# First heads' queries in two column ranges, keys loaded in the block in front

**Profiler page.** The page is one execution under the profiler, slowest core; times in us unless marked ns, Lnnn a source line. Parts: engine busy times, 40 slices in busy tenths (PEclk is TensorE's granted clock), DMA queues, the critical chain, the costliest instruction groups (busy, mean ns, idle before and its releaser), DMA issues. The chain is left out here.

```text
span 4118.9 us, 39706 instructions
## 1 busy us (share of the span) xinstructions
PE 3681.9 (89%) x14504; PEld 2462.0 (60%) x14504; DVE 2343.7 (57%) x4183; ACT 1485.5 (36%) x3057; POOL 1236.9 (30%) x844
## 2 busy tenths in 40 slices
PE   8888898999999999799777777777789998999999
PEld 6755586788788778443232232232257666677887
DVE  3673353677925373467777777777641763355361
ACT  1133244443232453144444444444431554333221
POOL 0012252344410014133333333333321222243443
PEclk9999999999989999899999999999999999999999
DMA  3211131224612222499999999999941211122222
GB/s 119 77 41 67 57 132 52 72 92 174 271 51 103 88 91 101 168 415 421 421 416 421 421 407 421 421 405 421 421 165 63 77 52 57 62 82 82 103 92 82
DMA packets 113966, 791.04 MB, mean 192 GB/s; under 512 B 13360, under 2 KB 13680, under 8 KB 22128
## 3 DMA queue, kind: packets, MB, share of 16 engines
q0 software_dynamic: 73728, 536.90, 31.5%
q1 hardware_dynamic: 40048, 251.63, 17.1%
HBM read 786.38 MB, written 2.10 MB: 191 GB/s over the span
## 5 line engine op out<-in xcount | busy, mean ns | idle before, releaser
L2852 PE MATMUL bank<-arena 128*128 128x512 f32 x1984 | 965.8, 614 | 264.7 <-ACT arena L2900 244.8
L965 PE MATMUL bank<-rounded,weights_hi 128*128 128x512 f32 (+1 forms) x2248 | 877.2, 390 | 43.1 <-DVE rounded L1049 16.0
L915 POOL TENSOR_TENSOR weights_lo<-weight_ring,weights_hi 128x1024 fp32r<-128x1024 f32 (+3 forms) x245 | 566.6, 2313 | 1109.0 <-ACT weights_hi L987 1108.8
L966 PE MATMUL bank<-rounded,weights_hi 128*128 128x512 f32 (+1 forms) x2248 | 868.3, 386 | 0.0
L967 PE MATMUL bank<-rounded,weights_lo 128*128 128x512 f32 (+1 forms) x2248 | 868.3, 386 | 0.0
L2852 PEld LDWEIGHTS bank<-arena 128*128 128x128 f32 x1984 | 348.3, 191 | 848.9 <-issue 828.3
L2944 DVE SCALAR_TENSOR_TENSOR arena<-arena,bank 128x1024 f32<-128x1024 f32 x512 | 624.6, 1221 | 341.2 <-DMA arena<-in_experts,arena 338.4
L2931 POOL DMA_INDIRECT arena<-in_experts,arena x512 | 480.7, 939 | 877.0 <-PE bank L2852 711.1
L987 ACT ACTIVATE weights_hi<-weight_ring 128x1024 fp32r<-128x1024 f32 (+3 forms) x297 | 299.1, 1007 | 947.8 <-PE bank L967 940.9
L965 PEld LDWEIGHTS bank<-rounded,weights_hi 128*128 128x128 f32 x2248 | 424.2, 189 | 147.9 <-issue 19.4
L967 PEld LDWEIGHTS bank<-rounded,weights_lo 128*128 128x128 f32 x2248 | 424.1, 189 | 85.9
(11 more groups left out here) (437 smaller groups left out, 4293.7 us busy)
## 6 DMA issues: line engine op xcount, KB each, us to landing
arena<-in_w_ada SPq DMA_DIRECT2D x48, 512.0 KB, 8.1
weight_ring<-in_w_up SPq DMA_DIRECT2D x22, 1024.0 KB, 5.0
weight_ring<-in_w_down SPq DMA_DIRECT2D x8, 1408.0 KB, 6.1
weight_ring<-in_w_ga SPq DMA_DIRECT2D x8, 1024.0 KB, 4.9
weight_ring<-in_w_gb SPq DMA_DIRECT2D x8, 1024.0 KB, 4.9
weight_ring<-in_w_q SPq DMA_DIRECT2D x8, 1024.0 KB, 9.1
arena<-in_experts,arena POOLq DMA_INDIRECT x512, 15.2
weight_ring<-in_w_mlp1a SPq DMA_DIRECT2D x8, 1024.0 KB, 4.8
```

The costliest lines, as they stand in the source:

```text
L915: eng.tensor_tensor(lo, raw(m), hi.bitcast(F32), ALU.subtract).then_inc(s.lo_made.sem, 1)
L965: pe.matmul(bank(n)[:, 0:p.n], hi[:, k - k0, :], x.hi(k), start=first, stop=False)
L966: pe.matmul(bank(n)[:, 0:p.n], hi[:, k - k0, :], x.lo(k), start=False, stop=False)
L2852: mm = pe.matmul(total[:, half * T:(half + 1) * T], diag[:, j, :], rows[:, j, D + half * T:D + (half + 1) * T], start=i % SLOTS == 0, stop ...
```

**Old kernel.**

| what | us |
|---|---|
| time before, median of 3 (lowest, highest) | 4124.14 (4122.24, 4129.01) |
| profiled execution: time, span | 4120.71, 4118.9 |
| busy in the span: TensorE, VectorE, ScalarE, GpSimd | 3681.9, 2343.7, 1485.5, 1236.9 |
| third slab of `w_q` asked for, at | 1698.05 |
| first and last gather asked for, at | 1711.0, 3013.1 |
| first dot product on VectorE, at | 1726.16 |

**Computes.**

```python
def chunk(xc):                       # 128 tokens at a time
    q = (xc @ w_q).reshape(PEER_CHUNK, PEER_HEADS, 2, PEER_HALF)
    s1 = jnp.einsum('thd,hnd->thn', q[:, :, 0], sub_keys_1)
    s2 = jnp.einsum('thd,hnd->thn', q[:, :, 1], sub_keys_2)
    v1, i1 = lax.top_k(s1, PEER_TOPK)
    v2, i2 = lax.top_k(s2, PEER_TOPK)
    ...                              # the 16 best of the 256 sums: idx, top_s
    g = jax.nn.softmax(top_s, axis=-1)
    u_sel = jnp.take(expert_u, idx, axis=0)
    act = jax.nn.gelu(jnp.einsum('thkd,td->thk', u_sel, xc))
    v_sel = jnp.take(expert_v, idx, axis=0)
    return jnp.einsum('thk,thkd->td', g * act, v_sel)
```

**Change tried.** The first tile's tokens (128 of 512 columns) of the first four query tiles are made ahead of everything else in the block, with the scores of each of the two heads behind them; after the tokens are turned, the other 384 columns of these four tiles follow in products of their own, with their weights loaded into TensorE again. ScalarE copies the two parts out separately. The keys and a small table (`iota`) are loaded at the end of the block in front, when five of the eight tiles of its last linear are copied out and one more. The three VectorE operations that make the modulation's factors (`gains`) move from the end of that block to a place behind a tile of its `w2_ry` linear.

```diff
-    ] + second_mixer(..., s.convolved.at(2 * FF_TILES)), dve_end=gains,
+    output_begun = s.tiles + 5 * DT + 1
+    ] + second_mixer(..., s.convolved.at(2 * FF_TILES), gains), sync_end=lambda sync: load_keys(s, sync, output_begun),
...
     def behind_ry(dve, step, t):
         if t == 0:
             conv_r(dve, step, RT - 1)
+        if t == 1:
+            gains(dve)
...
+    first_columns = lambda t: P if t < 2 * FIRST_HEADS else 0
...
         @block.sync
         def _(sync):
-            sync.dma_start(keys.rearrange("p c n -> p (c n)"), s.I["keys"]).then_inc(s.loaded.sem, 16)
-            sync.dma_start(choice.iota, s.I["iota"]).then_inc(s.iota_loaded.sem, 16)
...
+            def first_products(t):
+                wait_for_weights(t)
+                if t >= 2:
+                    pe.wait_ge(first_taken.sem, first_taken.at(t - 1))
+                for k in range(DT):
+                    mm = pe.matmul(s.ps[t % 2][:, 0:P], weights(t, k), n[:, k, 0:P], start=k == 0, stop=k == DT - 1)
+                mm.then_inc(first_made.sem, 1)
...
-                    mm = pe.matmul(s.ps[t % 2][:], w[:, k, t % 2 * P:(t % 2 + 1) * P], n[:, k, :], start=k == 0, stop=k == DT - 1)
+                    mm = pe.matmul(s.ps[t % 2][:, begin:T], weights(t, k), n[:, k, begin:T], start=k == 0, stop=k == DT - 1)
...
+            for c in range(FIRST_HEADS):
+                first_products(2 * c)
+                first_products(2 * c + 1)
+                if c == 0:
+                    pe.wait_ge(s.loaded.sem, s.loaded.at(16))
+                scores(c)
             turn_tokens(0)
-            pe.wait_ge(s.loaded.sem, s.loaded.at(16))
-            made = 0
-            for c in range(FIRST_HEADS):
-                until = 2 * DT * (c + 1) + 2
-                products(range(made, until))
-                made = until
-                scores(c)
+            made = 2 * DT * FIRST_HEADS + 2
+            products(range(made))
...
+            def take_first(t):
+                act.wait_ge(first_made.sem, first_made.at(t + 1))
+                act.activation(q[:, t, 0:P], s.ps[t % 2][:, 0:P], ACT.Copy).then_inc(first_taken.sem, 1)
...
+            for t in range(2 * FIRST_HEADS):
+                take_first(t)
             for c in range(FIRST_HEADS):
                 take(2 * c)
-                if c:
-                    choice.exp(act, c - 1)
+                choice.exp(act, c)
                 take(2 * c + 1)
-            choice.exp(act, FIRST_HEADS - 1)
...
+def load_keys(s, sync, output_begun):
+    sync.wait_ge(s.evac_done.sem, output_begun)
+    sync.dma_start(s.arena[:, 24 * T:28 * T], s.I["keys"]).then_inc(s.loaded.sem, 16)
+    sync.dma_start(Choice(s, s.arena[:, 68 * T:70 * T]).iota, s.I["iota"]).then_inc(s.iota_loaded.sem, 16)
```

More of the change, by code:

```diff
@@ L2333, in conv_glu @@
         part("w2_ax", s.n_split, store(lambda t: s.ax[:, t, :]), seam=Seam(s, "w_down", ln3, norm_mix)),
-    ] + second_mixer(s, s.act_tiles + 2 * FF_TILES + DT, s.tiles + 2 * DT, s.convolved.at(2 * FF_TILES)), dve_end=gains,
+    ] + second_mixer(s, s.act_tiles + 2 * FF_TILES + DT, s.tiles + 2 * DT, s.convolved.at(2 * FF_TILES), gains), sync_end=lambda sync: load_keys(s, sync, output_begun),
         ending=Seam(s, "w2_o", RowNorm(s, s.x, s.n, False, 1, s.col("norm_ffn"), None, None, (tile(63), tile(64)))))
@@ L2405, in build @@
     s.gates_ready = Counter(nc, "gates_ready")
+    s.first_queries = [Counter(nc, "first_queries_" + n) for n in ("made", "taken")]
     s.convolved, s.opened = Counter(nc, "convolved"), Counter(nc, "opened")
@@ L2418, in build, with second_inputs @@
         stage(s)
-def second_inputs(s, taken0, made0, convolved0):
+def second_inputs(s, taken0, made0, convolved0, gains):
     v = s.view
@@ L2598, in recurrence, with second_mixer @@
     ]
-def second_mixer(s, taken0, made0, convolved0):
+def second_mixer(s, taken0, made0, convolved0, gains):
     v = s.view
-    inputs = second_inputs(s, taken0, made0, convolved0)
+    inputs = second_inputs(s, taken0, made0, convolved0, gains)
     ga, gb, beside_out_a, gates = recurrence(s, taken0 + DT + 2 * RT, convolved0)
@@ L2782, in experts @@
     choice = Choice(s, s.arena[:, 68 * T:70 * T])
+    first_made, first_taken = s.first_queries
+    first_columns = lambda t: P if t < 2 * FIRST_HEADS else 0
     gate_final, combined, turned, used_pe = s.gate_final, s.combined, s.turned, s.used_pe
@@ L2811, in _, with weights, wait_for_weights @@
         def _(pe):
+            def weights(t, k):
+                w = s.ring[:, (first + t // 2) % RING, 0:kt * width].rearrange("p (k n) -> p k n", k=kt)
+                return w[:, k, t % 2 * P:(t % 2 + 1) * P]
+            def wait_for_weights(t):
+                if t % 2 == 0:
+                    slab = first + t // 2
+                    pe.wait_ge(s.slab_ready[slab % RING], (slab // RING + 1) * 16)
+            def first_products(t):
[5 more added lines that the diff above has]
+                mm.then_inc(first_made.sem, 1)
             def products(count):
@@ L2814, in products @@
                     t, k = divmod(m, DT)
-                    slab = first + t // 2
+                    begin = first_columns(t)
                     if k == 0:
[L2817 to L2820, removed]
-                    mm = pe.matmul(s.ps[t % 2][:], w[:, k, t % 2 * P:(t % 2 + 1) * P], n[:, k, :], start=k == 0, stop=k == DT - 1)
+                        if t < 2:
+                            pe.wait_ge(first_taken.sem, first_taken.at(2 * FIRST_HEADS - 1 + t))
+                        else:
+                            pe.wait_ge(s.evac_done.sem, tile0 + t - 1)
+                        if t >= 2 * FIRST_HEADS:
+                            wait_for_weights(t)
+                    mm = pe.matmul(s.ps[t % 2][:, begin:T], weights(t, k), n[:, k, begin:T], start=k == 0, stop=k == DT - 1)
                     if k == DT - 1:
@@ L2836, in scores @@
                 a, h = divmod(c, PEER_H)
-                if a == 0:
+                if c < FIRST_HEADS:
+                    pe.wait_ge(first_taken.sem, first_taken.at(2 * h + 2))
+                elif a == 0:
                     pe.wait_ge(s.evac_done.sem, tile0 + 2 * h + 2)
@@ L2886, in _ @@
             step = Chain(act, s.act_chain)
+            def take_first(t):
+                act.wait_ge(first_made.sem, first_made.at(t + 1))
+                act.activation(q[:, t, 0:P], s.ps[t % 2][:, 0:P], ACT.Copy).then_inc(first_taken.sem, 1)
             def take(t):
+                begin = first_columns(t)
                 act.wait_ge(s.units_done.sem, unit0 + t + 1)
-                act.activation(q[:, t, :], s.ps[t % 2], ACT.Copy).then_inc(s.evac_done.sem, 1)
+                act.activation(q[:, t, begin:T], s.ps[t % 2][:, begin:T], ACT.Copy).then_inc(s.evac_done.sem, 1)
             def weigh(i):
@@ L2998, in experts @@
     s.banked.passed(GROUPS)
+    for c in s.first_queries:
+        c.passed(2 * FIRST_HEADS)
     for c in (combined, turned, s.tokens_ready, s.tile_added):
```

**Outcome.** About level: a run takes 0.48% less time than it did.

| | before | after |
|---|---|---|
| median, us (lowest, highest; 5 runs each) | 4122.81 (4122.24, 4129.01) | 4103.76 (4100.40, 4108.84) |
| ratio of after to before | | 0.9952, 95% interval 0.9937 to 0.9966 |
| profiled execution, span, us | 4118.9 | 4102.0 |

The kernel is 19.05 us faster (4122.81 - 4103.76), and its time lies at the lower edge of the forecast range of 4103 to 4117; the forecast itself was a gain of 14.5 us. The interval of the ratio stands for a gain of 14 to 26 us, so the times alone do not tell 14.5 from 19; the traces do.

A forecast was written before the change was run, and what follows sets the result against it. Transfers bound the experts' gather stream (422 GB/s), so an earlier start moves the kernel's end. The first addition coming 13 to 16 us sooner was taken as 14.5 us off, giving 4109.5 us, range 4103 to 4117.

The forecast's parts named there:

- Start of the queries near 1675.7 us: At the experts' stage's start, TensorE could begin the queries near 1675.7 us instead of 1682.51, without keys and factors ahead.
- The moved keys and factors as a gain of 6.8 us at the start: Taking the keys' load and the factors out of the chain before the queries lets these start 6.8 us sooner.
- The narrow tiles at a quarter of a full pass, 3.8 us, some 6 with weight loads and the low clock: Before the first scores, 32 passes at a quarter of 0.48 us take 3.8 us, some 6 with weight loads and low clock.
- where 17 had been forecast: At the stream's start, the first gather leaves near 1694 instead of 1711.03, 17 us sooner.
- The first addition at 1714 to 1717 us, 13 to 16 us sooner: Row 0's addition, after the other 384 columns end near 1713, starts at 1714 to 1717 instead of 1729.87.
- That the first addition, and not the first gather, sets the gain: The ninth gather needs row 0 added, so of the first gather's 17 us only 13 to 16 last.
- That the stretch behind only shifts: The stretch behind the first addition is TensorE's (27.00 of 27 us busy, 331 GB/s) and only shifts.
- The third slab of query weights as the danger: Strongest way to no gain: the slab lands late, holding the first addition near 1730; time 4124 or 4127; within 0.2%: 0.09.

**Why the prediction was right in its way and too small in its size.**

**Main cause.** The narrow query tiles, made ahead of everything else on TensorE, make the kernel faster. With them alone, and the keys' load and the factors left where they had been, the kernel took 4101.85 us (ratio to before 0.9954, interval 0.9937 to 0.9971), as little as with the whole change (4103.76 us, ratio 0.9952). The keys and the factors moved alone gave 4119.45 us against 4121.75, a ratio of 0.9995 that is not clear of 1. The experts' stage is a stream of 512 gathers through eight buffers; the first scores now need 32 passes of 128 columns (5.23 us), where 36 passes of 512 (17.23 us) had been laid in front of them, and these passes no longer stand behind the turn of the tokens and the wait for the keys. So the first choice and the first gather come 18.0 us sooner, the first addition frees the first buffer 20.3 us sooner, and 19.1 us of that reach the third block. With the narrow tiles alone the trace shows 16.7 of these 19.1 us; that its time was as low lies within the spread of single runs. In that kernel the first gather came 16.1 us sooner: 6.3 us because the queries began sooner, and 9.9 us because the scores followed them by 7.19 us and not by 17.07. The new order with full-width tiles was not tried, so how much of the gain at the end belongs to the order and how much to the width is not shown.

**Start of the queries near 1675.7 us: right.** TensorE began at 1676.16, with the block in front 0.35 us later in that execution. From the start of the block's last normalisation pass on VectorE it is 5.68 us, where it had been 12.38.

**The moved keys and factors as a gain of 6.8 us at the start: right in size, wrong in cause.** The queries did begin 6.7 us sooner, but with the keys' load and the factors left where they had been they began 6.3 us sooner all the same, as TensorE makes the first two narrow tiles ahead of the turn of the tokens and of its wait for the keys. The keys landed (5.9 us) while these tiles were being made, and the scores did not wait for them. Moved alone, keys and factors did bring the first gather 5.9 us forward, of which 2.9 us were left at the last gather. Beside the narrow tiles they bring only 1.9 us at the first gather: 0.4 us of an earlier start, and 1.5 us of a higher granted clock in the first two tiles (0.74 and not 0.57). The two parts hide the same wait, so their separate gains don't add up.

**The narrow tiles at a quarter of a full pass, 3.8 us, some 6 with weight loads and the low clock: right.** The first two took 5.23 us, at a granted clock of 0.74 over 1676.1 to 1681.9; the next two took 3.74 us at full clock, which is 117 ns a pass; a quarter of a full pass (430 ns) is 108 ns. The weight loads fill 5.44 of the 6.00 us from 1681.9 to 1687.9 and hardly show in the passes. The passes in front of the first scores had been 36, and not 34 as the prediction said: two products of the next head had been laid there too, and they are gone as well. The first gather came 18.0 us sooner, where 17 had been forecast. The Trainium skill, "TensorE: Matmul & The Clock Gate", section "Step-by-step: what each phase is for", says that a weight load can be pulled ahead of matmuls in flight; this trace agrees, since the narrow tiles' weight loads lasted 192 ns in the median while their passes followed each other every 117 ns, and the first load of the third tile began at 1682.26, while the scores' passes ran until 1682.53.

**The first addition at 1714 to 1717 us, 13 to 16 us sooner: this step failed, it was mis-sized.** It came at 1711.65, 18.6 us sooner than 1729.87 when the 0.35 us of the block in front are taken off. Both heads' narrow tiles ended at 1686.1 and not 1689; the other columns' products began 0.87 us after the tokens' turn had begun, not 2 us; and only 1.19 us lay between the last product and the addition, as ScalarE had copied the fourth tile's other columns (from 1708.73 on) and loaded a table (1.28 us) beside TensorE's last passes. TensorE's other columns, by way of that copy, set this moment and not the first gather, as the first dot product had begun at 1705.09; in the kernel before it had come at 1726.16, behind the second head's choice, whose scores VectorE had waited 3.33 us for. A further 1.7 us were in the rows and not in the sum: the first addition had taken 3.70 us, behind 15.51 us in which TensorE idled, at a granted clock of 0.63 from 1729 to 1735. After the change it followed 1.19 us of idling and took 1.96 us. So the ninth gather moved by 20.3 us and not by 13 to 16.

**That the first addition, and not the first gather, sets the gain: right for the most part.** With ten products more ahead of the first addition (and ten fewer between the later ones) and the first gather unchanged, the ninth gather left 7.1 us later, the third block began 5.3 us later, and the time was 4107.66 us. The remaining 1.8 us were caught up.

**That the stretch behind only shifts: nearly.** Gathers 9 to 25 kept their shift of 20.3 us to within 0.1 us, but by gather 169 it was 19.1 us. All four changed kernels (the keys and factors alone, the narrow tiles alone, both, and both with ten products more ahead) lost 1.6 to 2.1 us between gathers 73 and 169, whatever their shift. They are all compared with one execution of the kernel before, so the loss may lie there as well; its cause stays open.

**The third slab of query weights as the danger: it did not come about.** It was asked for at 1698.41, and TensorE's 68 passes, the last four with weights from it, ran in one piece of 22.57 us.

**The time inside the range: in part luck.** It lies 0.8 us above the range's lower end, and two of its five runs lie below it. The path by way of the first addition held, but its term was too small: 14.5 us were taken off, while the ninth gather moved by 20.3 us and the third block by 19.1.

**What to carry to other kernels.**

Where a long stream through a ring of buffers bounds a stage, find the chain that ends at the first release of a buffer, not only the one that ends at the first request, and take out of it all work that the first tile doesn't need. Splitting a product's columns costs little as long as its weight loads hide behind the passes: a pass of 128 columns took 117 ns (32 in 3.74 us) and one of 384 columns 322 ns (tiles of 16 passes were copied out 5.16 us apart), together 439 ns, where an undivided one takes 430 ns (four between two additions, 1.72 us). Before adding up two savings on one chain, ask whether each still ends last once the other is made.

**What the runs showed of the hardware.**

- TensorE's clock at the start of one and the same work differed from kernel to kernel: behind 4.37 and 4.38 us of idling the first 32 narrow passes took 5.23 and 5.25 us (granted clock 0.74 in the first), behind 4.75 us they took 6.73 us (0.57). That the longer idling is the reason is not shown. These are three executions, and with the keys and factors moved alone TensorE had idled only 3.34 us and still had a granted clock of 0.56 from 1677.3 to 1681.0; there its passes ahead of the idling had been slow already (2.58 us for twelve passes that took 1.50 us in the other traces). The Trainium skill, "TensorE: Matmul & The Clock Gate", section "What's actually happening", gives 1.2 GHz after idling and 2.4 GHz once busy, and no step between; the rows agree in so far as a mean between 0.5 and 1 fits a stretch that holds both.
- With keys and factors moved alone, the first addition came behind 15.50 us of idling and took 3.75 us, and the granted clock from 1725 to 1733 was 0.58; in the kernel before it was 0.63 from 1729 to 1735. The four passes behind that addition took 3.19 us there and 1.88 us in the kernel before, and 1.3 us of an earlier start of 5.8 us were lost between the ninth and the tenth gather.
- TensorE and the transfers can both be full in one stretch: 27.00 of 27 us busy at 421 GB/s after the change, where the corresponding stretch of the kernel before, as full on TensorE, had 331 GB/s.
